# Asking for a weight chunk by what TensorE has used, in the last stage of a decoder step on eight cores

## The edit

From the eighth chunk of the last stage on, SyncE waits, besides the wait for the landing place, until the count `wide_used` (raised by TensorE after each chunk of the stage) shows that the chunk seven places ahead has been used. Landing places, homes, order of chunks and all other instructions stay.

```diff
@@ -64,6 +64,7 @@
 WIDE_SLOTS = 7
+LEAD = 7
 NB_U = FF // 512
@@ -1234,6 +1235,9 @@
                 elif c > ODIL0:
 
                     sp.wait_ge(tile_summed, mark["keys"])
+                if c >= WIDE0 + LEAD:
+
+                    sp.wait_ge(wide_used, c - WIDE0 - LEAD + 1)
                 src = io[name]
                 for i in at:
                     src = src[i]
```

## What the kernel has to compute

```python
D_MODEL, D_FF = 1024, 4096
def sqrelu_ffn(h, w_up, w_down):
    return jnp.square(jax.nn.relu(h @ w_up)) @ w_down
...
    for layer in range(DEPTH):
        ...
        xp = xp + yp
        xs = xs + ys
        xp = xp + sqrelu_ffn(rmsnorm(xp, norm_ffn[layer]), ffn_w_up[layer], ffn_w_down[layer])
        xs = xs + sqrelu_ffn(rmsnorm(xs, norm_ffn[layer]), ffn_w_up[layer], ffn_w_down[layer])
    y_prompt = rmsnorm(xp, norm_final)
    y_sample = rmsnorm(xs, norm_final)
```

## The kernel as it stood

| | |
|---|---|
| time, median of 3 runs | 711.13 us (709.52 to 737.86) |
| profiled execution | 715.18 us, span of core 3 713.4 us |
| spans of cores 0 to 7 | 696.5, 698.5, 712.1, 713.4, 702.9, 708.5, 697.9, 704.3 us |
| granted clock of cores 0 to 7 | 0.992, 0.994, 0.961, 0.959, 0.985, 0.982, 0.989, 0.984 |
| PE busy, core 3 | 678.8 us (95%) |
| DVE busy, ACT busy | 425.5 us (60%), 303.2 us (42%) |
| moved by DMA | 127.64 MB, mean 179 GB/s |

### One profiled run, no edit

The page is one execution under the profiler, slowest core; times in us unless marked ns, Lnnn a source line. Parts: engine busy times, 40 slices in busy tenths (PEclk is TensorE's granted clock), DMA queues, the critical chain, the costliest instruction groups (busy, mean ns, idle before and its releaser), DMA issues.

```text
span 713.4 us, 10902 instructions; the slowest of 8 cores (696.5 to 713.4 us)
## 1 busy us (share of the span) xinstructions
PE 678.8 (95%) x4439; PEld 610.7 (86%) x4439; DVE 425.5 (60%) x684; ACT 303.2 (42%) x472; POOL 222.7 (31%) x189
## 2 busy tenths in 40 slices
PE   8998999997998999999999999989999899999996
PEld 8876676765698999999999999989999788888884
DVE  5885787768447654422455354345566536897782
ACT  5433464646145343322243343212223167975741
POOL 0353142334309977424477540141000220000000
PEclk9999999999999999999999999999999988888887
DMA  8706103117415788778664533197545399999900
GB/s 216 231 0 182 31 25 119 60 59 227 167 60 206 220 246 243 245 211 235 193 199 156 177 119 119 40 297 247 184 172 180 145 293 343 327 319 323 311 2 30
DMA packets 23179, 127.64 MB, mean 179 GB/s; under 512 B 3706, under 2 KB 4867, under 8 KB 10506
## 3 DMA queue, kind: packets, MB, share of 16 engines
q1 hardware_dynamic: 22362, 122.24, 54.0%
q0 software_dynamic: 768, 4.72, 2.0%
HBM read 123.19 MB, written 14.75 MB: 193 GB/s over the span
## 4 chain that ended last, share of the span: by engine, by line
PE 84%; DVE 7%; DMA 3%; ACT 3%; issue 2%; SPq 1%; DVEq 0%; ACTq 0%
PE ps L507 15%; PE ps L508 15%; PE ps L511 15%; PE ps L1178 5%; PE ps L1142 5%; PE ps L755 4%; PE ps L519 3%; PE ps L1183 2%; PE ps L1146 2%; PE ps L799 2%; PE ps L770 2%; DMA wraw<-in_w_dkv 2%; DMA wraw<-in_w_uv 1%; PE ps L850 1%; PE ps L718 1%
## 5 line engine op out<-in xcount | busy, mean ns | idle before, releaser
L2242 POOL TENSOR_TENSOR whl<-wraw,whl 128x512 fp32r<-128x512 f32 (+2 forms) x82 | 93.2, 1167 | 91.5 <-ACT whl L1937 91.5
L1937 ACT ACTIVATE whl<-wraw 128x2048 fp32r<-128x2048 f32 (+3 forms) x66 | 74.6, 1168 | 102.1 <-PE ps L511 54.2
L507 PE MATMUL ps<-hA,whl 128*128 128x258 f32 (+1 forms) x312 | 93.0, 298 | 4.1 <-DVE dq L1741 2.7
L511 PE MATMUL ps<-hA,whl 128*128 128x258 f32 (+1 forms) x312 | 92.3, 296 | 0.0
L508 PE MATMUL ps<-hA,whl 128*128 128x258 f32 (+1 forms) x312 | 92.0, 295 | 0.0
L507 PEld LDWEIGHTS ps<-hA,whl 128*128 128x128 f32 x312 | 59.7, 191 | 4.8 <-issue 3.0
L2242 POOL TENSOR_TENSOR whlB<-wraw,whlB 128x512 fp32r<-128x512 f32 x36 | 48.1, 1367 | 42.4 <-ACT whlB L1937 42.4
L508 PEld LDWEIGHTS ps<-hA,whl 128*128 128x128 f32 x312 | 59.8, 192 | 0.0
L511 PEld LDWEIGHTS ps<-hA,whl 128*128 128x128 f32 x312 | 59.8, 192 | 0.0
L1459 DVE TENSOR_TENSOR whl<-wraw,whl 128x2048 fp32r<-128x2048 f32 x21 | 48.1, 2290 | 16.2 <-ACT whl L1937 16.2
L1953 ACT ACTIVATE uT<-tmp 128x322 fp32r<-128x322 f32 x32 | 15.2, 475 | 76.2 <-DVE tmp L1415 76.1
(11 more groups left out here) (362 smaller groups left out, 1781.0 us busy)
## 6 DMA issues: line engine op xcount, KB each, us to landing
wraw<-in_w_up SPq DMA_DIRECT2D x20, 1024.0 KB, 6.1
wraw<-in_w_down SPq DMA_DIRECT2D x20, 1024.0 KB, 6.6
wraw<-in_w_qkv SPq DMA_DIRECT2D x18, 1024.0 KB, 5.4
out_ds<-in_state SPq DMA_DIRECT2D x18, 512.0 KB, 8.4
tail_w<-in_w_up SPq DMA_DIRECT2D x6, 1024.0 KB, 8.7
tail_h<-in_w_up SPq DMA_DIRECT2D x6, 1024.0 KB, 11.7
tail_h<-in_w_down SPq DMA_DIRECT2D x6, 1024.0 KB, 7.2
tail_w<-in_w_down SPq DMA_DIRECT2D x6, 1024.0 KB, 6.9
```

What stands on the lines that cost most here:

```text
L507: pe.matmul(ps[:, 2 * u + a, 0:w], hi(k), rhs(k, 0)[:, c], start=first, stop=False)
L511: ins = pe.matmul(ps[:, 2 * u + a, 0:w], lo(k), rhs(k, 0)[:, c], start=False, stop=last)
L1937: ins = act.activation(dst(0), src, ACT.Copy)
L2242: ins = pool.tensor_tensor(dst[..., c], src[..., c], hi[..., c].bitcast(F32), ALU.subtract)
```

## Timing with the edit

The edit cost 0.93% of the run time.

The changed kernel takes 717.03 us (median of 4 runs, 715.98 to 717.86) against 710.76 us (median of 4 runs, 709.52 to 737.86). The ratio, 1.0093 with a 95% interval of 1.007 to 1.0116, leaves out the run of 737.86 us, which was in the slower state that a program on all eight cores has in some of its executions. The changed kernel is 6 to 7 us slower.

What follows compares the result with a forecast made beforehand. TensorE was taken to bound the last stage, with the DMA running ahead. No new TensorE wait and no foreseen clock effect gave a sum of 0 us, hence 710.5 us, range 704 to 718.

Steps and rivals of the forecast that it cites:

- no new wait of TensorE: Last stage: TensorE would not wait anew for weight chunks after the later asks, a sum of 0 us.
- ScalarE's high part: Last stage: for chunk c it needs the home chunk c - 7 leaves, so cannot start before the new ask.
- some 8 us: Last stage: the DMA idles this long before the first paced ask, then keeps almost the same load.
- The rival on the slower side: Last stage: transfers over 20 us, TensorE waits about 0.7 us for 25 chunks, 728 us; slower by over 2%: 0.07.
- The step that failed: Last stage: ask to use leaves 23 us, 20 at full clock; transfer, ScalarE and VectorE take at most 16 together.
- 4 to 9 us to spare at full clock: Last stage, lead of 20 us: 4 us spare in the worst case, 9 with the shorter DMA queue.
- a sum of 0: Last stage: the later asks were expected to change the kernel's time by 0 us.
- The worst landing that the step allowed: Last stage: transfer median of 11.7 us with a deep queue, against 6.9 with a short one.
- the engines' order: Last stage, work behind a landing: the forecast counted ScalarE 1.92 us and VectorE about 2.3 us.
- A third piece is the clock: Last stage: core 3 granted 0.81, core 5 1.00; nothing seen tying this to how early weights land.

## Review

### Why the prediction was wrong

The forecast was 710.5 us, no change, with a range of 704 to 718. The kernel takes 717.03 us, slower beyond the interval of the measurement. The number lies inside the range, but the mechanism that was forecast, no new wait of TensorE, did not hold.

**What cost the time.** The main cause is a pause of the DMA that the stage cannot win back. In the last stage the DMA is slower than TensorE at full clock: a chunk of 1 MB takes 3.14 us of DMA and 2.9 us of TensorE. Such a stage lives on its head start. Before, transfers ran without a break into the stage and the last weights landed 74 to 78 us after its start, 15 to 20 us ahead of its end. The change makes the DMA wait for TensorE's first use, so it stands still 6 to 11 us and the last weights land at +84 to +86 us. On every core at full clock the stage grew from 93.3 to 98 to 100 us.

**The runs behind it.** With the new wait on only the first four of the 25 paced chunks, the loss stayed whole (stage 99.1 us in the median). With the wait on only the last 13, the pause was shorter, the last landing came at +82 to +83, and the stage took 96.6 us. With a lead of nine places in place of seven it came at +78 to +79, and the stage took 93.3 to 93.8 us. With a lead of five it came at +96 to +104, and the stage took 110.7 to 118.3. So the length goes with the time of the last landing: up to about 79 us after the start nothing is lost, and beyond that each microsecond costs about one. In all these runs the cores at full clock that lost time ended the stage 12 to 15 us after the last landing.

**What was right.** ScalarE's high part could not have started before the new ask in any case; the DMA's pause was seen, as "some 8 us"; and a core at the low clock loses nothing. In the run with the wait on four chunks, two cores had 0.81 of the clock, the same pause, and a stage of 106.4 us without a wait, as before. The rival on the slower side, transfers of over 20 us and a wait of 0.7 us at each of 25 chunks for 728 us, did not come: on core 7 the paced transfers took 6.2 to 12.0 us, and TensorE waited four times, 5.3 us in all.

**The step that failed** was the one that put 4 to 9 us to spare at full clock and a sum of 0. It compared one chunk's way, from ask to use, at most 16 us, with seven pitches of TensorE, 20 us, and let the pause drop out of the sum. It had both rates at hand, 3.1 us of DMA for a chunk and 2.88 us of TensorE, and did not subtract them: 25 chunks x (3.14 - 2.9) = 6 us of head start are used up after the pause. On core 7 this shows as a way to landing that grows from 6.2 us for the first paced chunk, asked for at 610.74, to 12.0 us for the one asked for at 678.54. The worst landing that the step allowed was 11.7 us, so the landing alone would still have fitted; that figure was read on a core at the low clock, and it was luck that it came so near.

**A second part of the same step, the engines' order,** was mis-sized. The estimate took ScalarE and VectorE as 1.92 and 2.3 us behind a landing, 4.2 together. But both work in program order, and on core 7 they took 9.3 us for the chunk asked for at 675.78, whose way came to 20.7 us instead of 16: nothing of the lead of 20 us was left. The last relu stands behind four copies of ScalarE, three of which waited for a landing: it ran at 692.4 us where its input was summed at about 684.9, and VectorE's square and low parts stand behind it. TensorE waited 2.84 us for it on the slowest core. With that relu moved ahead of two of the copies this wait was gone on all eight cores, and 1.1 us of the 5.7 came back. How much the order costs in all stays open; no run took it away entirely.

**A third piece is the clock.** All eight cores had full clock in the body of the stage; but at its end, behind TensorE's waits, most had not. Core 4 after, TensorE's timeline:

```profile
677.38 2.11 PE L1179 MATMUL ps<-whlW,uH 128*128 128x512 f32 x8
...
685.63 0.66 PE L1167 MATMUL ps<-ident,tmp 128*128 128x128 f32 x4 [2.45 <-DVE tmp L1878]
686.23 3.36 PE L1179 MATMUL ps<-whlW,uH 128*128 128x512 f32 x8
689.39 1.46 PE L1184 MATMUL ps<-low_h,uH 128*128 128x512 f32 x4
```

and its windows around them (the stretch and its length, the busy time of TensorE, its weight loads, VectorE, ScalarE and GpSimd, then the granted clock, the DMA's busy share and GB/s):

```profile
680.00:684.00 4.00, 3.18 (x14) 2.25 (x12) 2.54 (x2) 2.69 (x2) 0.00 (x0) 1.00 0.99 346
684.00:688.00 4.00, 2.37 (x9) 1.88 (x10) 3.12 (x3) 3.40 (x5) 0.00 (x0) 0.85 0.38 141
688.00:692.00 4.00, 4.00 (x14) 3.15 (x14) 4.00 (x3) 0.33 (x1) 0.00 (x0) 0.73 0.00 0
```

After a wait of 2.45 us the granted clock fell from 2.4 GHz (1.00) toward 1.2 GHz (0.73 in the mean of 4 us), and eight matmuls that took 2.11 us took 3.36, the next four 1.46 in place of 1.09: 1.6 us more, as the last weights land. Six of the eight cores show a clock of 0.89 to 0.91 in the stretch from 680 to 700 us. Cores 1 and 7 keep 1.00 there, although core 7 has the longest wait, 2.84 us: a wait did not always bring the fall. The Trainium skill, TensorE: Matmul & The Clock Gate, section "HAM oscillation — how this bites in real kernels", says that waits for data between bursts of matmuls let the clock drop, and that the next burst then starts slow. The trace of core 4 agrees with that rule (0.73 after 2.45 us), and that of core 7 does not show it (1.00 after 2.84 us).

The Trainium skill, HBM Reference, section "Specifications (TRN2)", gives about 358 GB/s for a core when both of its pair stream. By that figure alone, an estimate, a chunk (1.05 million bytes) needs 2.9 us, no better than TensorE's pitch; the windows of core 7 show 320 to 346 GB/s, 3.14 us for a chunk in the mean, and the measurement decides.

### What to carry to other kernels

Before an ask is moved later, compare two rates and not one latency: if the DMA's time for a chunk is longer than the consumer's, the stage is paid for from the head start, and a pause before it is not won back. The check is the last landing against the end of the stage, on cores at each clock; here the profiled slowest core ran at the low clock, with 29 us between the two, and hid that the cores at full clock had 15 to 20, of which 12 to 15 were needed. A lead can be shortened until the last landing plus the work queued behind it, in program order, meets the last use: in the stage, nine places of eleven cost next to nothing here, seven cost 6 us and five 21. A row of landing times is to be compared on the same core: between two cores at different clocks it pointed the wrong way here.

### What the runs showed of the hardware that was not expected

The same stage has one of two lengths with the same instructions and no wait, 93.3 us or 106.4, as a pair of cores (2 and 3 in the kernel before, 0 and 1 in the run with the wait on four chunks) is granted 1.00 or 0.81 of the clock in it. A pair kept its 0.81 over all stretches of the stage, also after its transfers had ended. The early pause did not prevent it; whether it makes it rarer is not shown. What chooses the pair and the execution stays open.
